# First mixer of a two-layer hybrid backbone on eight cores: another order of its units, late convolutions on GpSimd, softmax denominators inverted on VectorE

## The edit

ScalarE no longer forms the reciprocals of the softmax denominators; VectorE does, with its reciprocal instruction, just ahead of the product that uses them. Four square roots move from ahead of the attention into it. The projections for convolutions 2 and 3 are both put inside the first attention half, VectorE copies them out of PSUM, and GpSimd computes both convolutions, as products followed by sums. Unit 5 is projected between gates 10 to 14, unit 6 after the gates; units 2 and later are rearranged accordingly, and some PSUM banks and DMA issues change place. The amount of computation is the same otherwise. The core of the diff:

```diff
@@ -86,19 +86,22 @@
 GATE_PP = [0, 2, 0, 1, 0, 1, 0, 1, 2, 0, 1, 0, 1, 0, 1, 0]
 GELU_N = (2, 4, 5, 6)
-CONV0, CONV1 = (0, 7, 14, 22), (7, 14, 22, 30)
-
-QK_PP = (3, 0, 3, 3, 3, 3, 3, 3)
-
-FILL = {1: [("ss", 2)], 3: [("q", 3, 0, 6)], 4: [("q", 3, 6, 8), ("k", 3, 0, 4)], 5: [("k", 3, 4, 8)], 8: [("ss", 3)],
-        10: [("xb", 0)], 11: [("xb", 1)],
-        18: [("q", 4, 0, 6)], 19: [("q", 4, 6, 8), ("k", 4, 0, 4)], 20: [("k", 4, 4, 8)], 23: [("ss", 4)],
-        25: [("q", 5, 0, 6)], 26: [("q", 5, 6, 8), ("k", 5, 0, 4)], 27: [("k", 5, 4, 8)],
-        28: [("q", 6, 0, 6)], 29: [("q", 6, 6, 8), ("k", 6, 0, 4)], 30: [("k", 6, 4, 8)], 33: [("ss", 6)],
-        34: [("q", 7, 0, 6)], 35: [("q", 7, 6, 8), ("k", 7, 0, 4)], 36: [("k", 7, 4, 8)], 39: [("ss", 7)],
-        43: [("ada", 3)], 47: [("ada", 4)], 51: [("ada", 5)]}
-
-NORMS_AT = {2: 2, 9: 3, 24: 4, 34: 6, 40: 7}
+CONV0, CONV1 = (0, 7, 14, 25), (7, 14, 25, 36)
+
+V_PS = (4, 5, 4, 5, 0, 1, 0, 1)
+
+QK_PP = (3, 2, 3, 3, 3, 3, 3, 3)
+
+FILL = {1: [("ss", 2)], 2: [("q", 3, 0, 8), ("k", 3, 0, 8)], 6: [("ss", 3)],
+        8: [("xb", 2, 0, 0, 4)], 9: [("xb", 2, 0, 4, 8)], 10: [("xb", 2, 1, 0, 4)], 11: [("xb", 2, 1, 4, 8)],
+        14: [("xb", 3, 0, 0, 4)], 15: [("xb", 3, 0, 4, 8)], 16: [("xb", 3, 1, 0, 4)], 17: [("xb", 3, 1, 4, 8)],
+        20: [("q", 4, 0, 4)], 21: [("q", 4, 4, 8)], 22: [("k", 4, 0, 4)], 23: [("k", 4, 4, 8)], 26: [("ss", 4)],
+        29: [("ss", 6)], 31: [("q", 7, 0, 4)], 32: [("q", 7, 4, 8)], 33: [("k", 7, 0, 4)], 34: [("k", 7, 4, 8)],
+        37: [("ss", 7)], 43: [("ada", 3)], 46: [("ada", 4)], 49: [("ada", 5)]}
+
+ADA_PS = {(0, 11): 4, (0, 14): 5}
+
+NORMS_AT = {3: 2, 7: 3, 30: 6, 38: 7}
...
@@ -475,14 +478,18 @@
                     elif t == 1:
                         ss(nb, 6 + d)
-        def xb(j, t):
+        def xb(j, t, k0=0, k1=8):
             use = ("in", "S0" if j < 2 else "S1")
             filled(use)
             if j == 2:
-                q.wait_ge(s_sig, 8)
+                q.wait_ge(s_qrs, 7)
             if j == 3:
-                q.wait_ge(s_qrs, 7)
-            mm8(PS[(0, 2, 2, 6)[j] + t], slab(use), slice((j % 2) * 128, (j % 2) * 128 + 128), t, s_xbm)
+                q.wait_ge(s_xf, 1)
+            w, c0 = slab(use), (j % 2) * 128
+            for k in range(k0, k1):
+                ins = e.matmul(PS[(0, 2, 6, 6)[j] + t], w[:, k, c0:c0 + 128], H[:, k, tk(t)], start=k == 0, stop=k == 7)
+            if k1 == 8:
+                ins.then_inc(s_xbm, 1)
         def gb(j, t):
             i = j * 2 + t
...
@@ -516,15 +523,13 @@
             filled(use)
             if k0 == 0 and half == 0:
                 if u == 1:
-                    q.wait_ge(s_sig, 7)
+                    q.wait_ge(s_sig, 2)
                 elif u == 2:
                     q.wait_ge(s_qrs, 1)
                 elif u == 4:
-                    q.wait_ge(s_cv, CONV1[3])
-                elif u in (3, 5, 7):
+                    q.wait_ge(s_xf, 2)
+                elif u in (3, 5, 6, 7):
                     q.wait_ge(s_qrs, 2 * (u - 1) + 1)
-                elif u == 6:
-                    q.wait_ge(s_adad, ADA_N[ADA_MIX[2]] + 1)
             c0 = half * 256 + (j % 2) * 128
             w = slab(use)
             for k in range(k0, k1):
...
@@ -657,21 +664,19 @@
             gates(4)
             qk(0, 1, 4, 8)
             gates(5)
-            values(4, 0, 4)
+            qk(1, 0, 0, 4)
             gates(6)
-            values(4, 4, 8)
+            qk(1, 0, 4, 8)
             gates(7)
+            qk_ss(0)
+            qk(1, 1)
+            values(4)
             values(5)
-            qk_ss(0)
             values(6)
+            qk_ss(1)
             values(7)
-            xb(2, 0)
-            xb(2, 1)
-            qk(1, 0)
-            qk(1, 1)
             qk(2, 0)
             qk(2, 1)
-            qk_ss(1)
             q.wait_ge(s_vz, 8)
             q.wait_ge(s_one, 1)
             q.wait_ge(s_ctx, 48)
@@ -682,12 +687,21 @@
                     gb(j, t)
             gates(8)
             gates(9)
+            gates(10)
+            qk(5, 0, 0, 4)
+            gates(11)
+            qk(5, 0, 4, 8)
+            gates(12)
+            qk(5, 1, 0, 4)
+            gates(13)
+            qk(5, 1, 4, 8)
+            gates(14)
+            ada(*ADA_MIX[1])
+            gates(15)
+            ada(*ADA_MIX[2])
             qk_ss(5)
-            for m in range(10, 16):
-                gates(m)
-            q.wait_ge(s_qrs, 11)
-            ada(*ADA_MIX[1])
-            ada(*ADA_MIX[2])
+            qk(6, 0)
+            qk(6, 1)
             attention(J_END[1], J_END[3])
             q.wait_ge(s_aob, 16)
             q.wait_ge(s_yb, 4)
...
@@ -890,16 +904,6 @@
             q.wait_ge(s_qrs, 2 * u + 1)
             act(RSq, RSq, AF.Exp, scale=-0.5).then_inc(s_qrs, 1)
-        def quotient(ci):
-            q.wait_ge(s_ao, CALL_END[ci])
-            q.wait_ge(s_aob, ci)
-            for h in range(2):
-                rows, den = slice(h * 64, h * 64 + 64), slice(64 - h * 64, 128 - h * 64)
-                ins = act(RD[rows, :], PS[4 + ci % 2][den, h * 256:(h + 1) * 256], AF.Ln)
-            ins.then_inc(s_ard, 1)
-            q.wait_ge(s_ard, 2 * ci + 1)
-            act(RD, RD, AF.Exp, scale=-1.0).then_inc(s_ard, 1)
-
         def attention(n0, n1):
             for n in range(n0, n1):
                 q.wait_ge(s_as, n + 1)
@@ -912,11 +916,11 @@
                     act(out, PP[n % 2][:], AF.Exp).then_inc(s_ae, 1)
                 else:
                     act(out, PP[n % 2][:], AF.Exp, bias=par("ctx")).then_inc(s_ae, 1)
-                if n - 2 >= n0 and ITEMS[n - 2][3]:
-                    quotient(ITEMS[n - 2][0])
                 if n in NORMS_AT:
                     qk_rs(NORMS_AT[n])
-            quotient(ITEMS[n1 - 1][0])
+                if n == 3:
+                    for jd in range(4):
+                        root(jd)
         def tap(j):
@@ -932,13 +936,14 @@
                 gelu(i)
             for m in range(8):
                 sigmoid(m)
-            for jd in range(4):
-                exp_a(jd)
             qk_rs(0)
-            for jd in range(4):
-                root(jd)
+            exp_a(0)
+            exp_a(1)
             qk_rs(1)
+            exp_a(2)
+            exp_a(3)
             attention(0, J_END[1])
+            qk_rs(4)
             for j in (2, 3):
                 gelu2(j)
             for m in range(8, 16):
...
@@ -1193,8 +1192,12 @@
                 stt(cs[:, :, 0:254], xs[:, :, 2:256], w, cs[:, :, 0:254], ALU.mult, ALU.add).then_inc(s_cv, 1)
                 stt(cs[:, 0:3, 254:256], xs[:, 1:4, 0:2], wm(3, j), cs[:, 0:3, 254:256], ALU.mult, ALU.add).then_inc(s_cv, 1)
                 q.wait_ge(s_cv, n + 7)
-                q.wait_ge(s_bdm, 4 * (j - 1))
-                e.tensor_copy(out=XCB[j % 2], in_=xc).then_inc(s_cv, 1)
+                e.tensor_copy(out=XCB[j], in_=xc).then_inc(s_cv, 1)
+
+        def xb_f32(j):
+            q.wait_ge(s_xbm, 2 * j + 2)
+            q.wait_ge(s_us, j - 1)
+            e.tensor_copy(out=T2[j - 2], in_=PP[3][:]).then_inc(s_xf, 1)
         def i_xc(jd):
             q.wait_ge(s_sig, 2 * jd + 2)
...
@@ -1250,6 +1254,11 @@
             q.wait_ge(s_kc, u - 1)
             e.tensor_copy(out=QF[u % 2], in_=PP[QK_PP[u]][:]).then_inc(s_qe, 1)
+        def qk_sq(u):
+            q.wait_ge(s_qe, u + 1)
+            q.wait_ge(s_qss, u)
+            tt_(SQq, QF[u % 2], QF[u % 2], ALU.mult).then_inc(s_qsq, 1)
+
         def qk(u):
             j, t = u // 2, u % 2
             qf, kf = QF[u % 2][:, 0:512], QF[u % 2][:, 512:1024]
@@ -1262,7 +1271,13 @@
         def divided(ci):
             j, c = CALLS[ci]
-            q.wait_ge(s_ard, 2 * ci + 2)
+            q.wait_ge(s_ao, CALL_END[ci])
+            q.wait_ge(s_aob, ci)
+            for h in range(2):
+                rows, den = slice(h * 64, h * 64 + 64), slice(64 - h * 64, 128 - h * 64)
+                ins = e.reciprocal(out=RD[rows, :], in_=PS[4 + ci % 2][den, h * 256:(h + 1) * 256])
+            ins.then_inc(s_ard, 1)
+            q.wait_ge(s_ard, ci + 1)
             if j == 0:
                 q.wait_ge(s_nv[2], 32)
                 q.wait_ge(s_vz, 8)
...
@@ -1288,86 +1303,83 @@
                 for step in range(1, 4):
                     conv(j, step)
             qk_f32(0)
+            qk_f32(1)
+            vout(4)
+            vout(5)
+            qk(0)
+            vout(6)
+            a_a(0)
+            vout(7)
+            qk(1)
+            a_a(1)
+            qk_f32(2)
+            a_a(2)
+            a_a(3)
+
             i_xc(0)
-            vout(4)
             i_xc(1)
-            vout(5)
+            qk(2)
             i_xc(2)
-            vout(6)
             i_xc(3)
-            vout(7)
-            a_a(0)
-            a_a(1)
-            a_a(2)
-            qk(0)
-            qk_f32(1)
-            a_a(3)
-            qk_f32(2)
-            for step in range(4):
-                conv(2, step)
-            qk(1)
```

(106 more changed lines are left out.)

## The program it belongs to

```python
proj = h @ w_in                        # (1024, 2560)
q, k, v, xb, gb = split(proj)          # 512 wide each
q = rms_norm(q, q_g) * 0.125           # per head of 64
k = rms_norm(k, k_g)
o = softmax(scores of q, k and the cached context, + bias) @ v      # attention
xc = b + sum_j shift_j(xb) * w[j]      # depthwise convolution, 4 taps
r, i = sigmoid(block_diag(xc)), sigmoid(block_diag(xc))             # the gates, two directions
a = exp(8 * r * log_sigmoid(lam)); u = sqrt(1 - a*a) * (i * xc)
h_t = a_t * h_(t-1) + u_t              # scans, forward and backward
y = concat(o, (h_fwd + h_bwd) * gelu(gb)) @ w_out
```

## Baseline

| what | before |
|---|---|
| time, median of 3 runs | 1358.85 us (1357.23 to 1362.21) |
| the profiled execution: its own time / span of its slowest core | 1363.25 us / 1361.4 us |
| spans of the eight cores | 1352.9 to 1361.4 us |
| granted TensorE clock, mean of the cores | 0.959 to 0.967 |
| busy, whole span: TensorE / VectorE / ScalarE / GpSimd | 90% / 41% / 31% / 8% |
| 340 to 540 us (most of the mixer), of 200 us: TensorE / VectorE / ScalarE / GpSimd busy | 147.0 / 118.7 / 131.2 / 31.6 us |
| chain that ended last: TensorE / DMA / VectorE / ScalarE | 79% / 7% / 5% / 4% |

### Profiler output for the unedited kernel

The page is one execution under the profiler, slowest core; times in us unless marked ns, Lnnn a source line. Parts: engine busy times, 40 slices in busy tenths (PEclk is TensorE's granted clock), DMA queues, the critical chain, the costliest instruction groups (busy, mean ns, idle before and its releaser), DMA issues.

```text
span 1361.4 us, 17426 instructions; the slowest of 8 cores (1352.9 to 1361.4 us)
## 1 busy us (share of the span) xinstructions
PE 1222.2 (90%) x6414; PEld 564.6 (41%) x6414; DVE 555.5 (41%) x843; ACT 421.5 (31%) x602; POOL 106.1 (8%) x162
## 2 busy tenths in 40 slices
PE   0596999999688578999899999999998999999999
PEld 0242444444243234444344444444444544444444
DVE  0232421236865463545343544445454243432111
ACT  2351111136675865521111233111133245111100
POOL 1200000002301010011000000100000000100000
PEclk9997999999798689999999999999998999999999
DMA  9899755606332439359996304999523513995011
GB/s 175 170 162 169 112 94 92 114 1 105 78 65 45 82 68 165 62 81 168 170 172 106 62 1 73 165 168 170 109 44 125 93 23 55 160 172 102 9 62 55
DMA packets 27938, 139.75 MB, mean 103 GB/s; under 512 B 5072, under 2 KB 5328, under 8 KB 15952
## 3 DMA queue, kind: packets, MB, share of 16 engines
q0 software_dynamic: 22096, 121.12, 53.2%
q1 hardware_dynamic: 5760, 17.52, 3.7%
HBM read 251.33 MB, written 8.40 MB: 191 GB/s over the span
## 4 chain that ended last, share of the span: by engine, by line
PE 79%; DMA 7%; DVE 5%; ACT 4%; issue 3%; POOL 1%; DVEq 0%; ACTq 0%; POOLq 0%; SPq 0%
PE pp L371 43%; PE pp L446 22%; DMA RING<-wgu 4%; PE pp L470 4%; DMA RING<-wada 3%; PE pp L713 2%; ACT SCR L775 2%; PE pp L531 1%; PE pp L606 1%; ACT H L775 1%; PE pp L591 1%; DVE WD L1007 1%; ACT WD L775 1%; PE pp L401 1%; PE pp L594 1%
## 5 line engine op out<-in xcount | busy, mean ns | idle before, releaser
L371 PE MATMUL pp<-H,RING 128*128 128x512 bf16 x2944 | 651.1, 383 | 36.6 <-DMA RING<-wgu 20.6
L371 PEld LDWEIGHTS pp<-H,RING 128*128 128x128 bf16 x2944 | 288.4, 99 | 389.5 <-issue 54.5
L775 ACT ACTIVATE SCR<-pp 128x512 f32<-128x512 f32 (+2 forms) x230 | 154.3, 673 | 547.3 <-PE pp L371 486.4
L446 PE MATMUL pp<-HID,WD 128*128 128x512 bf16 x1408 | 306.3, 379 | 0.0
L1007 DVE TENSOR_TENSOR HID<-SCR,pp 128x512 bf16<-128x512 f32 x176 | 120.9, 687 | 358.3 <-PE pp L371 357.6
L446 PEld LDWEIGHTS pp<-HID,WD 128*128 128x128 bf16 x1408 | 137.1, 98 | 164.3
L1010 DVE SCALAR_TENSOR_TENSOR X<-pp,COEF,X 128x512 f32<-128x512 f32 x96 | 72.1, 751 | 220.7 <-PE pp L446 191.2
L775 ACT ACTIVATE SCR<-X 128x512 bf16<-128x512 f32 (+1 forms) x96 | 58.8, 625 | 221.2 <-DVE X L1010 192.8
L1010 DVE SCALAR_TENSOR_TENSOR SCR<-RING,SCF,SCR 128x512 f32<-128x512 bf16 x133 | 99.6, 749 | 8.7 <-DVE SCR L1014 0.5
L1007 DVE TENSOR_TENSOR SCR<-X,SCR 128x512 f32<-128x512 f32 x96 | 62.2, 685 | 31.3 <-ACT SCR L775 31.2
L775 ACT ACTIVATE H<-SCR,MOD,COEF 128x512 bf16<-128x512 f32 x96 | 71.7, 804 | 7.3 <-DVE SCR L1007 7.2
(11 more groups left out here) (95 smaller groups left out, 617.6 us busy)
## 6 DMA issues: line engine op xcount, KB each, us to landing
RING<-wgu POOLq DMA_DIRECT2D x44, 1024.0 KB, 17.7
RING<-wada POOLq DMA_DIRECT2D x36, 1024.0 KB, 12.1
WD<-wdn POOLq DMA_DIRECT2D x44, 512.0 KB, 24.0
RING<-win POOLq DMA_DIRECT2D x5, 1024.0 KB, 9.0
X<-xin SPq DMA_DIRECT2D x2, 2048.0 KB, 13.3
RING<-wout POOLq DMA_DIRECT2D x4, 1024.0 KB, 10.0
yout<-X SPq DMA_DIRECT2D x16, 256.0 KB, 2.0
RING<-btab POOLq DMA_DIRECT2D x4, 896.0 KB, 9.0
```

The source lines that it names most:

```text
L371: ins = e.matmul(out, wv[:, k, cols], H[:, k, tk(t)], start=k == 0, stop=k == 7)
L446: ins = e.matmul(PS[4 + g % 2], WD[:, f, d * 128:(d + 1) * 128], HID[:, f, tk(t)], start=f == 0, stop=f == NF - 1)
L775: return e.activation(out=out, in_=in_, func=func, **kw)
```

## A guess before measuring

In the first mixer TensorE was taken to wait for normalised q and k, exponentials and gates. Gains 7 + 4.3 + 4 + 3, less 3, made 15 us, hence 1344 us; range 1328 to 1364 us, 8 times in 10.

## Measured

The edit cost 1.1% of the run time.

| | before | after |
|---|---|---|
| time, median | 1359.23 us | 1375.42 us |
| ratio, 95% interval | | 1.0111 (1.0096 to 1.0126) |
| spans of the eight cores | 1352.9 to 1361.4 us | 1359.7 to 1374.0 us |
| the profiled execution, its own time / span | 1363.25 / 1361.4 us | 1375.55 / 1374.0 us |
| busy: TensorE / VectorE / ScalarE / GpSimd | 1222.2 / 555.5 / 421.5 / 106.1 us | 1215.9 / 606.2 / 404.9 / 142.4 us |

The change made the kernel 1.1% slower, 16 us by the medians.

The account below looks back on a forecast made before the run.

Parts of the forecast that it names:

- The reciprocals: On VectorE in the attention: price at 256 columns called hardly known from 203 ns on 8; no cost in the sum.
- strongest way to slower: Reciprocals about 1.6 us dearer than products add 51 us to VectorE; attention calls wait, convolutions come late: about 1370 us.
- A start of the attention 7 us earlier: Before the first attention half: late convolutions off VectorE, unit 1 normalised sooner, part of a projection moved out; 7 us gained.
- Unit 6 between the halves and unit 7 sooner, 4.3 + 4 us: Unit 6 projected during the gates, not the second half, saves 4.3 us; unit 7 following sooner saves about 4 of 4.93.
- quotients off ScalarE, 3 us: Quotients leaving ScalarE free 18.8 us of its time, mostly beside TensorE work, so 3 us counted as gain.
- Roots and slower convolutions, 3 us lost: Roots inside the attention hold up exponentials, and gates may wait for the slower convolutions; 3 us lost.
- VectorE and GpSimd slowing each other: Both may slow each other: a product of 1.22 us took 2.66 us while GpSimd worked; no separate term in the sum.

## Review

### Why the prediction was wrong

The main cause of the measured slowdown is the price of the reciprocal on VectorE. Each of the 32 instructions takes 1.754 us where a product or a copy of the same shape takes 0.42 us, 56.1 us in all, and in the attention VectorE had too few pauses for them: over 350 to 440 us of one core its busy time rose from 57.9 to 77.8 us, though both late convolutions had left it, and of the first attention half alone it was busy 86% against 60%. With the reciprocals put back on ScalarE the kernel took 1353.96 us instead of 1375.42; with a copy of the denominators in their place, which leaves the division out, 1350.29; with the reciprocals alone moved, in the kernel before, 1384.38 against 1358.56 us.

- **The reciprocals (the step that failed).** The prediction put no cost for them into its sum of 15 us gained. It had one reciprocal to go by, 0.203 us for 8 columns, said rightly that this hardly tells the price of 256, and then counted them as free in the likeliest case. As its strongest way to slower it named about 1.6 us more per instruction, 51 us on VectorE, and 1370 us. Measured: 1.33 us more, 32 x 1.33 = 42.7 us, and 1375 us; the term put at nothing was worth 20 to 22 us of the kernel's time. Of that way, the price and the attention calls waiting for their accumulators were right (6.8 us of TensorE's waits on one core). Convolutions that come after the gates want them were not seen in the changed kernel, where a gate waited 1.0 us, and about 7 us of the loss came from a transfer that this way did not name, so that 1370 us lies so near to 1375 us partly by luck. Its weight was wrong: a chance of 0.16 for slower, where the only row on the matter left the price open. The row also held a warning: at 8 columns the reciprocal took 203 ns and a product of the same size 168 ns. If those 35 ns grow with the columns, they are 1.1 us at 256, an estimate not far from the 1.33 us measured.
- **A start of the attention 7 us earlier.** Right in sign, too small: 12.2 us in the mean, 12.2 to 12.5 us core by core. In the traces TensorE's wait for the keys' cast falls from 9.46 us (core 0) to 1.39 us (core 6), and 16 products of the third convolution's projection, 3.6 us, leave the stretch; no run took the two apart. In the changed kernel the first half took it back, 82.1 against 68.2 us; with reciprocals on ScalarE and the late weight's product moved, the half lasted 68.4 us, so that the start was kept.
- **Unit 6 between the halves and unit 7 sooner, 4.3 + 4 us; quotients off ScalarE, 3 us.** Right for the second half, but hidden in the changed kernel, whose second half lasted 68.2 against 66.3 us. With quotients back on ScalarE it lasted 55.7 us, 10.6 less than in the kernel before, where 8.3 us had been counted. The stretch between the halves paid for part of it: with the late product moved as well it took 42.1 us against 30.1, of which TensorE waited 8.0 us for GpSimd, and 33.4 us when the fourth convolution was cut to one tap. The term for the quotients is seen best where a copy stood in for the reciprocal: 52.3 against 55.7 us in the second half, 66.9 against 68.2 us in the first, together 4.7 us where 3 had been counted. That run compares a short VectorE instruction with ScalarE's two functions, so it bounds this gain rather than measures it alone.
- **Roots and slower convolutions, 3 us lost.** Too small, and one part was missing. Ahead of one exponential ScalarE loaded a table, made the four roots and loaded a table again, from 369.27 to 376.14 us of core 6, and TensorE waited 3.30 us for that exponential: the roots alone used up about the 3 us. The convolutions on GpSimd took 23.8 and 20.6 us, somewhat over the 15 to 20 us named. In the changed kernel a gate waited only 1.0 us for them, but the transfer of a modulation weight, issued by GpSimd behind the second, made TensorE wait 8.3 to 12.4 us on the eight cores. Moving its product behind the projection of unit 6 brought 7.6 us, with the stretch between the halves 5.1 us shorter in the mean of the cores. The prediction looked at the convolutions as work, and not at what else waits in GpSimd's program. Without the long reciprocals the convolutions come into sight themselves: cutting the fourth to one tap was worth a further 7.7 us (9.1 us by the ratios).
- **VectorE and GpSimd slowing each other.** It is there, with one GpSimd product of 4.61 us beside one of 2.84 us of the same shape, as in the kernel before with 2.66 against 1.22 us on VectorE. The Trainium skill, page "SBUF — State Buffer", section "SBUF: two separate sides", says that these two engines share a pair of ports, which one instruction holds whole while the other waits; of VectorE this concerns instructions in a two-port mode, or with two SBUF inputs against a GpSimd instruction that reads SBUF. The times agree with it: the product of 4.61 us began at 414.88 us, during a scan on VectorE that ended at 416.85 us. No run here took this cost by itself.

The loss can be split in steps: the rest of the change gains 10.6 us (1347.93 against 1358.56 us); the reciprocals on top of it cost 19.9 us (1367.80 against 1347.93); the place of the late product costs 7.6 us (1375.42 against 1367.80). In another order the shares are others. The reciprocals cost 21.5 us with the late product in its place, and 25.8 us in the kernel before; the late product costs 6.0 us with the reciprocals on ScalarE.

What stays open: the 6.85 us that VectorE waits for a store of keys ahead of unit 2, with 8.0 us of TensorE behind it, remain in every kernel with the new order (6 to 8 us of TensorE's time on each core); whether they can be won back was not tried. Nor did a run move the roots back ahead of the attention.

### What to carry to other kernels

Before an operation moves to another engine, its price there has to be known at its real shape; where the trace has it only at a few columns, compare it there with a plain operation of the same size; the sum must carry the upper price and the chance must say so, or the instruction must be timed first. An engine busy in 41% of the span may have no free time in the very stretch where the work goes: read its busy time there, with what is added. When long work goes to an engine that also issues transfers, follow each transfer behind it to the instruction that needs its data.

### What the runs showed of the hardware

- A reciprocal of 64x256 from PSUM took 1.748 to 1.760 us in all 32 cases of core 6, by an estimate 6.3 ns for each column beyond 8, from this and the 0.203 us at 8 columns; a copy of the same shape took 0.421 us. The Trainium skill, page "VectorE: DVE Perf Modes", section "First, the fixed hardware budget", says that the reciprocal is an iterated divide with a repeat count of 8, and gives no time. No run shows how the instruction works; what they show is 4.2 times the copy's length at this shape.
- On GpSimd a product of 128x1020 with one value per partition took 2.84 us in three of its four cases on core 6 and 4.61 us in the one that began during a scan on VectorE. That is longer than the sum of two arrays of 128x1023 (2.0 us in two cases, 2.35 us in the other two), while a product and sum with two values per partition over 128x1024 took 1.19 us in the fourth convolution, and 3.06 us in the third, where it began during a scan. The slow one also goes over rows of 255 columns, and the fast one does not; no run tells whether it is the rows or the form of the instruction. The change's taps are of the slow kind.
